# One decoder layer in one kernel: cross attention and experts in one block, the routing chain in a new order, split rows moved into the merge's turns

### What is the reference?

```python
xn = rmsnorm(x, g_mix); u = xn @ w_in
o_rw, o_ml, o_pool = rwkv7(...), mlstm(...), pool_mix(...)
g = sigmoid(u_gate)
merged = g[0] * (o_rw @ w_up_rwkv) + g[1] * (o_ml @ w_up_mlstm) + g[2] * (o_pool @ w_up_pool)
x = x + merged @ w_out
mem_k, mem_v = rmsnorm(mem, g_mem) @ wk, rmsnorm(mem, g_mem) @ wv
x = x + softmax(q @ mem_k) @ mem_v @ wo
t = rmsnorm(x, g_moe)
grp = argmax(t @ w_r1 + b_r1)                  # 4 groups
top_v, top_i = top_k((t @ w_r2 + b_r2)[grp], 2)  # 8 experts in the group
gate = softmax(top_v) * softmax(t @ w_r1 + b_r1)[grp]
x = x + sum over the two experts: gate * (silu(t @ w_g) * (t @ w_u)) @ w_d   # 32 experts
y = rmsnorm(x, g_final)
```

### What was edited?

The last two stages share one block, so each engine goes on from one to the other by semaphores alone. In the merge each row is split in the turn that follows it, and only the last one after the turns; the memory's rows are handled in six tiles, three or two at a time, and GpSimd makes their low parts ahead of the squares of the same tile. The first half of the third weight group is queued at the eighth output tile, the second at the last. Three of the six sums of squares run before the last logits. The choice of the two experts uses the instructions for the eight largest values and their places; ranks are matmuls on rounded operands, the count of tokens comes after the first expert group, the first gather goes by thirds with half the copies, only the first 512 features are scaled before it, and matmuls whose result nobody reads run on TensorE during the choice. The body of both stages is indented by one level less, which the diff leaves out; it is cut to its core.

```diff
@@ program @@
-            stage_cross(nc, ctx, A, O, locals())
-            stage_moe(nc, mix, A, O, locals())
+            with nc.Block() as block:
+                attended = stage_cross(nc, mix, A, O, locals())
+                stage_moe(nc, mix, A, O, locals())
...
@@ stage_merge @@
-        SUM_AFTER = 6
-        WITH_MEM = range(SUM_AFTER + 2, SUM_AFTER + 10)
+        SUM_AFTER = 7
+        MEM_ROWS = {SUM_AFTER + 2 + n: rows for n, rows in enumerate((range(3), range(3, 6), range(6, 9), range(9, 12), range(12, 14), range(14, 16)))}
...
                     else:
                         split_out(0)
+                    if not (first and d == 0):
+                        act.wait_ge(v.sem, v.at(f"m{d - 1}", i) if d else v.at("m3", i - 1))
+                        copy(m_h[:, bass.ds(i * 4 + d - 1, 1), :].rearrange("p o t -> p (o t)"), merged_row(i * 4 + d - 1)).then_inc(mh, 1)
                     act.wait_ge(v.sem, v.at(f"s{d}", i))
...
             turns(act, turn)
-            for k in range(KD):
-                if k % 4 == 0:
-                    act.wait_ge(v.sem, v.at("m3", k // 4))
-                copy(m_h[:, k, :], mrg[:, k, :]).then_inc(mh, 1)
+            act.wait_ge(v.sem, v.at("m3", N - 1))
+            copy(m_h[:, KD - 1, :], mrg[:, KD - 1, :]).then_inc(mh, 1)
...
                     else:
                         rest_out(0)
+                    if not (first and d == 0):
+                        dve.wait_ge(mh, i * 4 + d)
+                        tt(m_l[:, bass.ds(i * 4 + d - 1, 1), :].rearrange("p o t -> p (o t)"), merged_row(i * 4 + d - 1),
+                           m_h[:, bass.ds(i * 4 + d - 1, 1), :].rearrange("p o t -> p (o t)"), ALU.subtract).then_inc(ml, 1)
                     dve.wait_ge(q.sem, q.at(f"G{d}", i))
...
-                if j in WITH_MEM:
-                    for k in range(2 * (j - WITH_MEM[0]), 2 * (j - WITH_MEM[0]) + 2):
+                if j in MEM_ROWS:
+                    for k in MEM_ROWS[j]:
...
-            for j in range(KD + 1):
-                if j < KD:
-                    evacuated(pool, j)
-                    add_square(acc_r[:, :], res[:, j, :], j, summed_r)
-                if j - 1 in WITH_MEM:
-                    for k in range(2 * (j - 1 - WITH_MEM[0]), 2 * (j - 1 - WITH_MEM[0]) + 2):
+            for j in range(KD):
+                if j - 1 in MEM_ROWS:
+                    for k in MEM_ROWS[j - 1]:
                         pool.wait_ge(mem_high, k + 1)
                         tt(mem_l[:, k, :], mem[:, k, :], mem_h[:, k, :], ALU.subtract).then_inc(mem_rest, 1)
+                evacuated(pool, j)
+                add_square(acc_r[:, :], res[:, j, :], j, summed_r)
...
@@ stage_cross, TensorE @@
-                if j:
+            if 0 < j < KD - 1:
                     by_token(j - 1)
+        pe.wait_ge(squared, 2 * (KD - 1) - 1)
+        for c in range(len(ROWS)):
+            mm(ps[:, 2, c:c + 1], acc[:, c * P:(c + 1) * P], K("ones", b=1), start=(c == 0), stop=False)
+        routed(KD - 2)
...
@@ stage_moe, SyncE @@
-            group(2, 0)
+        for u, after in enumerate((KH - 1, KD - 1)):
+            sp.wait_ge(attended["pe"].sem, attended["pe"].at(f"w{after}"))
+            load_half(sp, A, env, 2, 0, u)
             sp.wait_ge(qr.sem, qr.at("x"))
             load_half(sp, A, env, 3, 0, 0, extra, first_in[0])
...
@@ stage_moe, TensorE @@
+        ones = K("ones")
+        pe.wait_ge(squared, 1)
+        for c in range(C):
+            ins = mm(ps[:, 2, c:c + 1], square[:, c * P:(c + 1) * P], ones[:, 0:1], start=False, stop=(c == C - 1))
+        qr.done(ins, "sum")
             pe.wait_ge(ar.sem, ar.at("y"))
...
-            pe.wait_ge(squared, 1)
-            earlier, ones = K("lt_le", b=P), K("ones")
-            for c in range(C):
-                mm(ps[:, 3, c:c + 1], acc[:, c * P:(c + 1) * P], ones[:, 0:1], start=True, stop=False)
-                ins = mm(ps[:, 3, c:c + 1], square[:, c * P:(c + 1) * P], ones[:, 0:1], start=False, stop=True)
-            qr.done(ins, "sum")
+
+        def unused(n):
+
+            for k in range(n):
+                mm(ps[:, 3, 0:256], warm[:, 0, k, :], warm[:, 1, 0:2, :].rearrange("p k n -> p (k n)"), start=True, stop=True)
+        unused(4)
+        for step, n in (("gmax", 6), ("le", 6), ("top", 3)):
+            pe.wait_ge(vr.sem, vr.at(step))
+            unused(n)
+        pe.wait_ge(fixed, 2)
             pe.wait_ge(vr.sem, vr.at("sel"))
             for c in range(C):
                 for e in range(c + 1):
-                    left = (earlier if e == c else ones)[0:ROWS[e], :]
-                    ins = mm(ps[:, 0, c * NE:(c + 1) * NE], left, sel[0:ROWS[e], e, :], start=(e == 0), stop=(e == c))
+                ins = mm(ps[:, 0, c * NE:(c + 1) * NE], (lt_r if e == c else ones_r)[:, :], sel[:, e, :], start=(e == 0), stop=(e == c))
             qr.done(ins, "rank")
-            for e in range(C):
-                ins = mm(ps[:, 4, 0:NE], ones[0:ROWS[e], :], sel[0:ROWS[e], e, :], start=(e == 0), stop=(e == C - 1))
-            qr.done(ins, "count")
...
+        def first_gather():
+
+            for c in range(C):
+                pe.wait_ge(chosen, c + 1)
+                for k in range(4):
+                    ins = mm(ps[:, k // 2, k * P:(k + 1) * P], x2t[:, c, k * P:(k + 1) * P], put[:, c, :],
+                             start=(c == 0 and k % 2 == 0), stop=(c == C - 1), skip_group_check=True)
+                    if c == C - 1 and k % 2:
+                        qr.done(ins, ("g0a", "g0")[k // 2])
...
             def first_turn():
-                pe.wait_ge(chosen, C)
-                pe.wait_ge(ar.sem, ar.at("scaled"))
-                qr.done(gather(0), "g0")
+            pe.wait_ge(ar.sem, ar.at("scaled0"))
+            first_gather()
...
                 experts(0, 0)
                 q.left_out(pe, "s0", 0, KH)
+            for e in range(C):
+                ins = mm(ps[:, 4, 0:NE], ones_r[:, :], sel[:, e, :], start=(e == 0), stop=(e == C - 1))
+            qr.done(ins, "count")
+            pe.wait_ge(ar.sem, ar.at("scaled"))
                 qr.done(gather(1), "g1")
...
@@ stage_moe, ScalarE @@
-            act.wait_ge(qr.sem, qr.at("x"))
-            act.wait_ge(vr.sem, vr.at("inv"))
-            for c, n in enumerate(ROWS):
-                ins = fn(x2t[0:n, c, 1536:2048], ps[0:n, 5 + c, :], ACT.Copy, scale=rstd[0:n, c:c + 1])
-            ar.done(ins, "z")
+
+        def scaled(lo, hi):
             for c, n in enumerate(ROWS):
-                ins = fn(x2t[0:n, c, 0:1536], x2t[0:n, c, 0:1536], ACT.Copy, scale=rstd[0:n, c:c + 1])
-            ar.done(ins, "scaled")
+                ins = fn(x2t[0:n, c, lo:hi], x2t[0:n, c, lo:hi], ACT.Copy, scale=rstd[0:n, c:c + 1])
+            return ins
+        act.wait_ge(vr.sem, vr.at("inv"))
+        ar.done(scaled(0, 512), "scaled0")
             act.wait_ge(vr.sem, vr.at("gdiff"))
             ar.done(fn(ex[:, :, :], ex[:, :, :], ACT.Exp), "ex")
             act.wait_ge(vr.sem, vr.at("dv"))
             ar.done(fn(gates[:, :, 1:2], gates[:, :, 1:2], ACT.Exp), "e2")
+        act.wait_ge(qr.sem, qr.at("x"))
+        for c, n in enumerate(ROWS):
+            ins = fn(x2t[0:n, c, 1536:2048], ps[0:n, 5 + c, :], ACT.Copy, scale=rstd[0:n, c:c + 1])
+        ar.done(ins, "z")
+        ar.done(scaled(512, 1536), "scaled")
...
@@ stage_moe, VectorE @@
-            then(ts(pen[:, :, :], pen[:, :, :], 1e30, -1e30, ALU.mult, ALU.add), "pen")
+        le = L[:, :, 4:36].rearrange("p c (g e) -> p c g e", g=4)
+        then(stt(out=le, in0=pen[:, :, :].unsqueeze(3).to_broadcast([P, C, 4, 8]), scalar=-1e30, in1=le, op0=ALU.mult, op1=ALU.add), "le")
+        for c in range(C):
+            ins = nc.vector.max(top[:, c, :], L[:, c, 4:36])
+        then(ins, "top")
+        vr.done(tt(gates[:, :, 1:2], top[:, :, 1:2], top[:, :, 0:1], ALU.subtract), "dv")
             for c in range(C):
-                ins = tt(by_group(L[:, :, 4:36])[:, c], by_group(L[:, :, 4:36])[:, c],
-                         pen[:, c, :].unsqueeze(2).to_broadcast([P, 4, 8]), ALU.add)
-            then(ins, "le")
+            ins = nc.vector.max_index(index[:, c, :], top[:, c, :], L[:, c, 4:36])
+        then(ins, "index")
             for n in range(2):
-                then(red(top[:, :, n:n + 1], le, AX.X, ALU.max), f"top{n}")
-                then(tt(score[:, :, :], le, wide(top[:, :, n:n + 1], NE), ALU.is_ge), f"eq{n}")
-                then(stt(out=score[:, :, :], in0=score[:, :, :], scalar=-1000.0, in1=number.to_broadcast([P, C, NE]),
-                         op0=ALU.mult, op1=ALU.add), f"idx{n}")
-                then(red(first[:, :, n:n + 1], score[:, :, :], AX.X, ALU.min), f"first{n}")
-                then(tt(pick[n][:, :, :], score[:, :, :], wide(first[:, :, n:n + 1], NE), ALU.is_equal), f"one{n}")
-                if n == 0:
-                    then(stt(out=le, in0=pick[0][:, :, :], scalar=-2e30, in1=le, op0=ALU.mult, op1=ALU.add), "le2")
```

(307 more changed lines are left out.)

1056 lines of the change are left out of this document (394 added, 662 removed).

### Where does the old version spend its time?

One profiled execution on the slowest core, in us unless ns is written; L12 is line 12 of the kernel. 1 busy time (PEld: TensorE's weight loads), 2 busy tenths in 40 slices (PEclk: granted clock), 3 DMA queues, 4 the chain that ended last, 5 costly groups with the idle time before them and its releaser, 6 DMA issues. The chain is left out here.

```text
span 1891.3 us, 37000 instructions
## 1 busy us (share of the span) xinstructions
PE 1730.7 (92%) x14989; PEld 1428.2 (76%) x14989; DVE 907.7 (48%) x1610; ACT 605.7 (32%) x897; POOL 268.1 (14%) x286
## 2 busy tenths in 40 slices
PE   7999999999999999999989999999889867877776
PEld 7999999998788788877869999999676433434333
DVE  6553445556676577657655445555342212211213
ACT  5343224334244334424434333344442101110012
POOL 0560003112100110010010004830140000000002
PEclk9999999999999999999999999999989988888887
DMA  7445354444234222323333355355738999999994
GB/s 271 164 172 190 112 181 143 161 162 148 99 103 145 91 100 102 118 80 121 120 130 144 145 211 229 141 220 218 314 160 332 422 429 428 428 428 428 428 427 208
DMA packets 46601, 408.99 MB, mean 216 GB/s; under 512 B 6580, under 2 KB 8376, under 8 KB 16696
## 3 DMA queue, kind: packets, MB, share of 16 engines
q1 hardware_dynamic: 46520, 407.81, 55.2%
HBM read 396.62 MB, written 11.18 MB: 216 GB/s over the span
## 5 line engine op out<-in xcount | busy, mean ns | idle before, releaser
L391 PE MATMUL ps<-x_high,w_high 128*128 128x288 f32 x928 | 256.3, 303 | 10.6 <-ACT w_high L597 9.9
L392 PE MATMUL ps<-x_rest,w_high 128*128 128x288 f32 x928 | 252.2, 298 | 0.0
L391 PEld LDWEIGHTS ps<-x_high,w_high 128*128 128x128 f32 x928 | 176.4, 190 | 14.0 <-ACT w_high L597 11.4
L392 PEld LDWEIGHTS ps<-x_rest,w_high 128*128 128x128 f32 x928 | 176.4, 190 | 0.5
L554 ACT ACTIVATE w_high<-w_raw 128x2048 fp32r<-128x2048 f32 x57 | 109.1, 1915 | 149.9 <-DMA w_raw<-in_w_main 96.0
L1106 PE MATMUL ps<-x_high,r_high 128*128 128x288 f32 x512 | 144.0, 305 | 0.0
L663 DVE TENSOR_TENSOR w_rest<-w_raw,w_high 128x2048 fp32r<-128x2048 f32 x58 | 136.4, 2357 | 11.4 <-ACT w_high L554 11.3
L2567 PE MATMUL ps<-half_a,xg 128*32 128x512 f32 x240 | 81.9, 846 | 63.2 <-DMA half_b<-in_w_egu 62.9
L1106 PE MATMUL ps<-rx_low,r_high 128*128 128x288 f32 x480 | 133.7, 303 | 0.0
L396 PE MATMUL ps<-x_high,w_rest 128*128 128x288 f32 x928 | 132.3, 295 | 1.0 <-DVE w_rest L663 1.0
L396 PEld LDWEIGHTS ps<-x_high,w_rest 128*128 128x128 f32 x928 | 126.1, 188 | 1.2 <-DVE w_rest L663 1.2
(11 more groups left out here) (605 smaller groups left out, 3800.3 us busy)
## 6 DMA issues: line engine op xcount, KB each, us to landing
w_raw<-in_w_main SPq DMA_DIRECT2D x57, 1024.0 KB, 4.8
ring<-in_w_g SPq DMA_DIRECT2D x32, 1024.0 KB, 4.9
half_a<-in_w_egu SPq DMA_DIRECT2D x15, 2048.0 KB, 18.5
half_b<-in_w_egu SPq DMA_DIRECT2D x15, 2048.0 KB, 22.9
ring<-in_w_u SPq DMA_DIRECT2D x32, 512.0 KB, 3.6
ring<-in_w_gate SPq DMA_DIRECT2D x8, 2048.0 KB, 8.2
ring<-in_w_out SPq DMA_DIRECT2D x8, 2048.0 KB, 7.9
half_d<-in_w_egu SPq DMA_DIRECT2D x8, 2048.0 KB, 21.0
```

The source lines that it names most:

```text
L391: mm(o, high[:, t % 2, k, :], x_h[:, k, :], start=(k == 0), stop=False)
L392: ins = mm(o, high[:, t % 2, k, :], x_l[:, k, :], start=False, stop=False)
```

### How long did it take before?

| | |
|---|---|
| median of 3 runs | 1890.61 us |
| profiled execution, its own time | 1893.36 us |
| its span | 1891.3 us |
| PE / DVE / ACT / POOL busy | 1730.7 / 907.7 / 605.7 / 268.1 us |
| moved over the span | 408.99 MB, mean 216 GB/s |
| slices 31 to 40 of 40, GB/s | 332 422 429 428 428 428 428 428 427 208 |

### Faster or slower?

Change in run time: -0.97%.

The changed kernel takes 1871.45 us (median of 5 runs, 1870.82 to 1875.72) beside 1891.97 us for the kernel before in the same comparison. The ratio is 0.9903 with a 95% interval of 0.9888 to 0.9918: 0.97% faster, about 18.3 us (15.5 to 21.2 by the interval; the two medians lie 20.5 us apart). The forecast was 1876.5 us, within 1871 to 1882, from a gain of 14 us.

The account below looks back on a forecast made before the run. TensorE was taken to set the pace from merge to last output tile, the weight stream from the first expert group on. Merge's 5 us plus routing's 9.2 us, about 14 us, gave 1876.5 us, range 1871 to 1882.

Parts of the forecast that it names:

- That the reload of the first group's buffers sets the end: Weight stream: an earlier end of the first expert group frees its buffers, restarts the stream and is kept to the end.
- The routing, estimated at 9.2 us: Routing after the last output tile: sums, selection, ranks and gather together 9.2 us sooner, first group ending near 1416.5.
- last addition to the use of the sums of squares (3): Routing: without the block's boundary and with three of six sums taken earlier, the sums end 3 us sooner.
- to the first rank matmul, the selection (2): Routing, selection: about 20 dependent VectorE steps become about a dozen, 2 us less.
- to the gather: ranks and places (2): Routing: ranks in rounded single passes, and fewer of them, 2 us less.
- to the first expert group: gather and copy (2.2): Routing: first gather at the later pace, 5.60 us for 48 against 5.05 us for 24, 2.2 us less.
- the pace of a later gather: Routing: 5.60 us for 48, against 5.05 us for 24 in the first gather, assumed for the new first gather.
- The merge and the projections, put at "about 5 us": Merge and projections: nearly all of TensorE's waits of 1.5, 0.9 and 3.0 us removed, about 5 us.
- The half of the third weight group that is queued at the eighth output tile: Weight stream: 2 MB, 4.9 us, moved into the idle stretch, not a gain by itself.
- The strongest way to no gain: Turns: copy and subtraction hold up the next split, TensorE waits 0.9 us in 15 tiles, time 1891 us; thought unlikely.

### Why was the prediction right, and where it was too small?

**The main cause.** The weights of the experts stream at 428 GB/s nearly to the end, and the stream restarts when the first expert group has freed its buffers. The change brings that moment forward by two amounts that add up: 9.88 us in the routing behind the last output tile, and 8.51 us in the merge and the projections ahead of it. Their sum, 18.4 us, agrees with the timed ratio of 0.9903, which gives 18.3 us. With the old merge stage put back alone the ratio is 0.9947, so the rest of the change is worth about 10.0 us and the merge part about 8.3 us, with some 4 us of uncertainty on the latter.

The forecast gain was 14 us. The measured 1871.45 us lies only 0.45 us inside the range of 1871 to 1882 us; that it still lies inside owes something to luck, as one term was 3.5 us too small.

**That the reload of the first group's buffers sets the end: right.** In both kernels the transfers idle before it (DMA share 0.01 over 8 us before, 0.00 over 3 us after) and run full behind it, and from it to the end 465.36 and 464.46 us pass.

**The routing, estimated at 9.2 us: right in size, 9.88 us.** The terms, from the last output tile's addition on, with the estimates in brackets:

| step | before, us | after, us | gained, us |
|---|---|---|---|
| last addition to the use of the sums of squares (3) | 5.08 | 2.05 | 3.03 |
| to the first rank matmul, the selection (2) | 6.71 | 5.02 | 1.69 |
| to the gather: ranks and places (2) | 4.39 | 1.58 | 2.81 |
| to the first expert group: gather and copy (2.2) | 5.74 | 3.39 | 2.35 |
| first expert group | 3.70 | 3.70 | 0.00 |

With the two stages in separate blocks the reload comes 1.19 us later, so about 1.1 us of the first row are the boundary. Without the 19 unread matmuls (their result is never used) it comes 2.55 us later, 0.63 us of it in ranks and places and 1.92 us in the gather: about half of those two rows is TensorE's clock. The granted clock falls to half (1.2 GHz) while TensorE still runs the small matmuls ahead of the selection: in the kernel before it is 0.50 from 1404 us, and the wait for the selection begins only at 1405.29 us; in the changed kernel it is 1.00 up to 1392 us, 0.77 in the next microsecond and 0.50 from 1393 to 1395 us, with TensorE busy throughout. The unread matmuls bring it back: it is at full (2.4 GHz) from 1396 us, just ahead of the ranks. The Trainium skill, "TensorE: Matmul & The Clock Gate", Part 1, says that the default state is throttled and that activity releases the throttle; the trace agrees, with a clock of 0.50 in the ranks without these matmuls and 1.00 with them. The forecast took over the pace of a later gather without naming what would bring it; without these matmuls the gather takes 4.84 us instead of 2.92 us, against 5.05 us in the kernel before. How the other half of the two rows, 2.6 us, is shared between rounded operands, fewer rank matmuls and half the copies, no run shows.

The selection's step with the eight largest values and their places is short: 0.38 us for three maxima and 0.58 us for three pairs of loading the values and finding them. The Trainium skill, "Vector Engine (DVE) Microarchitecture Reference", section 3.9, describes this pair as a separate pass for the places of the maxima; the trace agrees, with MATCH_VALUE_LOAD of 0.07 to 0.09 us ahead of each FIND_INDEX8 of 0.19 us.

**The merge and the projections, put at "about 5 us": the term that was too small, 8.51 us.** The forecast added up TensorE's listed waits of 1.5, 0.9 and 3.0 us as if all that late data costs stood there. With the old merge stage put back, 8.15 us of the 8.51 us come back in the trace; its two parts below are read from traces, and no run takes them apart.

- First output tile: 3.54 us gained against the wait of 1.5 us. From the turns' last product to the first row it is 2.73 us before and 1.06 us after; from there to the tile's low part 6.14 us before and 4.27 us after. In the kernel before, with the wait filled by 12 unread matmuls, the clock stayed at full and the rows still took 5.88 us: one every 0.37 us, as fast as VectorE subtracts (5.99 us for 16), where TensorE needs 0.27 us for one. So 1.6 us are the pace of the rows, 0.27 us the clock, and the rest of the 3.54 us the wait. Waits of 0.1 us per row are no entry among the waits.
- Memory's rows: 8.51 - 3.54 = 4.97 us gained. The first tile that reads them takes 5.65 us instead of 11.01 us (first row to the next tile's first row), 5.36 us less against listed waits of 3.0 us: behind the waits its low part took 3.43 us for 16 matmuls, in a stretch with a clock of 0.79, and takes 2.03 us after the change, at 1.00. The tile of `w_out` beside the memory's sum takes 6.83 us instead of 7.97 us, 1.14 us less against a listed wait of 0.9 us. Against this go three tiles of `w_out` in which ScalarE now copies three of the memory's rows before it splits the next weights: they take 6.68, 7.09 and 7.11 us where the others take 6.40 us, 1.68 us in all, and the list of waits shows 0.9 us of it.

**The half of the third weight group that is queued at the eighth output tile: right that it is not a gain by itself.** With both halves at the last tile the reload came at the same place (15.83 against 15.74 us behind the last addition), and from it to the end 462.73 us passed against 464.46 us, so a loss of 4.9 us, the time of one half on the stream, does not show. Whether the early half saves up to 1.5 us stays open.

**The strongest way to no gain: did not come.** It was that the copy and subtraction now made in each turn would hold up the next split and cost TensorE some 0.9 us in each of 15 tiles. Two turns' weights are queued 19.17 us apart before and after.

**What the change did not make.** The spans differ by 21.6 us, of which 1.22 us arise before the changed code. The 1.09 us in the cross attention need not be a gain: from the second load of keys to the last addition, two kernels with the same code in it took 95.3 us at a mean clock of 0.98 and 98.0 us at 0.95. Nor need the 0.90 us behind the reload: that stretch took 461.60 to 466.81 us in the kernels measured here.

### What carries over to other kernels?

Behind a stage bound by transfers, look for the event that restarts the stream, and count every engine's path to it; bytes moved into an idle stretch can bring little while the stream would run dry before that event anyway (here nothing that the runs resolve, of the 4.9 us that the half takes on the stream). When work that was done in one go between two stages moves inside the first, count its whole pace against that of the engine that consumes it, and the slow matmuls behind each pause, not the listed wait alone; and look for the pauses that the moved work opens where it now stands (here 1.68 us). A short chain on other engines can be worth filling with unread matmuls when a TensorE step that follows is on the path, but where another engine sets the pace they bring almost nothing.

### What did the runs show of the hardware?

19 unread matmuls during the selection raised the granted clock from 0.50 to 1.00 in the ranks and brought the reload 2.55 us forward; 12 of them in a wait of 1.5 us raised it from 0.84 to 1.00 and saved 0.27 us, since VectorE set the pace. The clock fell to half while TensorE was busy with small matmuls (in the changed kernel 1.00 up to 1392 us and 0.50 from 1393 us, with no wait between). The boundary of a block brought the reload 1.19 us later. The same code took 95.3 us in one kernel and 98.0 us in another, at a mean granted clock of 0.98 and 0.95: differences of 1 to 3 us between single profiles of this kernel need not come from the code.
